# A hybrid decoder trunk: two attention units scored ahead of the last state output, the compressed scores on another semaphore, the second weight slice issued earlier

## The chip, the cores and the metric

The kernel runs on one core of one Trainium2 chip. The metric is device time in microseconds (us) of one execution, given as the median over several runs. The core has five engines that run their own instruction streams and meet through semaphores: PE (TensorE, matrix products; its weight loads are listed as PEld), DVE (VectorE), ACT (ScalarE), POOL (GpSimd) and SP (SyncE, which here only issues transfers). A suffix q (SPq) marks an engine's own queue of DMA issues. [...]

## The reference

Two layers over a sequence of 512 tokens of width 1024. What matters of it:

```python
for layer in range(DEPTH):                       # DEPTH = 2
    h = rms_norm(x, attn_norm[layer])
    proj = h @ w_in[layer]                       # 1024 x 2716
    (q_n, kv_n, g_n, z, xbc, dt_raw, q_f, k_f, v_f, f_f) = jnp.split(proj, split_pts, axis=-1)
    o_nsa = nsa_mixer(...)   # 4 heads: compressed, selected and window branches, gated
    o_ssd = ssd_mixer(...)   # 8 heads: causal conv, chunked state-space scan, gated RMS norm
    o_fox = fox_mixer(...)   # 4 heads: causal softmax with a forgetting bias
    x = x + jnp.concatenate([o_nsa, o_ssd, o_fox], axis=-1) @ w_out[layer]
    h = rms_norm(x, ffn_norm[layer])
    x = x + (swiglu(h, w1, w3, w2) if layer % 2 == 0 else moe_ffn(h, ...))   # top 2 of 8 experts

# inside ssd_mixer, chunks of 128 tokens, and its end
y = (y_diag + y_off) + xs * d_skip[:, None]
y = y * silu(z);  return rms_norm(y, norm_g)
# inside nsa_mixer, per block of queries
p_c = masked_softmax(q @ kc * scale)             # kc, vc: 31 compressed keys and values
out = gb[..., 0:1] * o_c + gb[..., 1:2] * o_s + gb[..., 2:3] * o_w
```

All data are float32.

## The kernel before, in words

**Exact products.** A float32 operand is split into a high part (ACT) and the low remainder (DVE), and each product is three matmuls (`three`, L933 to L935): high by high, high by low, low by high.

**One loop over the layers** on each engine holds everything, and each engine's order is the order in which the code is written. Engines meet by counted semaphores; there is no planner.

**Projection.** The columns of `w_in` come in seven slices (`W_IN`): j = 0 and 1 hold three channel units each (a unit is 128 channels by 512 tokens), j = 2 to 6 hold four token units each. SP loads slice j into `w_raw[j % 2]`, ACT splits it (`split_hi`, L1516), DVE takes the remainder (`split_lo`, L1938; a part of slice 0 is split elsewhere, on POOL and at L1980 and L2418), PE multiplies, ACT moves each unit's result away (L1524, `move_units`). A slot of `w_raw` is loaded again when the low parts of the slice in it are done.

**SP's queue.** In layer 0 SP issues x, the norm's gain and slice 0 (`load_w0`, L523). In both layers there follow 14 small loads of parameters (L566; a stack of rows that PE transposes at L972 is made of them), the initial rows of a slot table (`slot_rows`, L567), and then slice j = 1 and the others (L544). For layer 1, slice 0 is already loaded while layer 0's last dense chunks run, followed by the gain and by the `y_sb` loads (L625), rows of the output so far that DVE adds at L2428.

**State part (SSD).** Four chunks c of 128 tokens. ACT and DVE make a decay matrix (DVE's multiply is L2116), PE multiplies it into y in eight matmuls (L1100), state and old state are handled beside it (L1072 multiplies the old state), and DVE makes y in up to four steps: bank 5 times `e_acs` (L2132), two additions (L2147, L2148), and the gate (XH, L2152), which counts the semaphore `y_gated`. ACT squares the result for the norm (`square_y`, L1621). The compressed keys and values of NSA are also accumulated by PE in chunks 0 and 1; a block of five short DVE steps (here "the key block", L2124 to L2127 and L1918) copies them out and takes their mean square, in chunk 3, ahead of the last y. It counts `kc_ms`.

**Attention.** 48 units u: 16 of the FoX heads, in four groups of tokens, then 32 of the NSA heads (two branches) in four groups. Each goes through scores (PE, L1118 to L1122), a row maximum (DVE, L2188), an exponential (ACT, L1645), a turn (PE transposes, L1127), a copy of the turned probabilities `probT` (ACT at L1662 for the second and third group of either kind, else DVE at L2214), and weigh (PE, L1136). In one step of the loop PE issues scores(u), turn(u − 2) and weigh(u − 3). Three banks hold scores. `scores(2)` waits until the last y is gated, as it uses bank 5, and `scores(0)` waits for `kc_ms`.

**Compressed scores.** Per NSA group i, PE's `cmp_scores(i)` (L1147 to L1149) writes into bank 4, whose other half holds the weighed compressed values of group i − 1. DVE's `finalize` of a group reads them with its first multiply into `o_acc` (L2175), then takes four further steps up to the result in XH (L2179), which counts `o_read`. `cmp_scores(i)` waits for `o_read`.

**Behind it** follow the output projection, then the dense network of layer 0 (chunks of 256 columns, twice 11 of them, whose low parts DVE counts in `f_lo`, L2365) or the routed experts of layer 1.

## Time and profile before

| | |
|---|---|
| median of 3 runs | 2250.04 us (2249.13 to 2254.2) |
| the profiled execution | 2238.47 us, its span 2236.8 us |
| mean granted clock of PE | 0.958 |
| PE busy | 2070.0 us, 93% of the span, 10830 matmuls |
| PE weight loads busy | 1737.0 us, 78% (beside the matmuls) |
| DVE busy | 1321.7 us, 59% |
| ACT busy | 1087.4 us, 49% |
| POOL busy | 196.4 us, 9% |
| moved by DMA | 415.30 MB, 186 GB/s over the span |

The span runs from the first to the last instruction of the profiled execution; 1.67 us of that execution's time lie around it. That execution is 11.57 us shorter than the median of the timed runs. Engines work side by side, so their shares do not add up to the span; an engine's idle time matters only where another waits for it at the end. In a timeline, the bracket behind an instruction gives how long its engine had stood idle and what released it; of several waits that is the one that came last by the profile, and the weight load of a matmul can name another than the matmul.

### The profile page before, as it was taken

What the parts mean: (1) busy time and instruction counts of PE and PEld (TensorE: products, weight loads), DVE (VectorE), ACT (ScalarE), POOL (GpSimd) and SP (SyncE); (2) the same over time, 40 slices, a digit from 0 to 9 for tenths busy, and PEclk for the clock granted to TensorE, in tenths of its full rate; (3) what the DMA queues carried; (4) which work ended last, traced back from release to release, by engine and by line L of the source; (5) the groups of instructions that cost most, each with busy time, mean ns of one, the idle gap of its engine ahead of it and who ended that gap; (6) DMA issues with size and microseconds to landing.
All of it is one profiled execution on the core that took longest, in us unless ns stands there. A gap on an engine that the chain in (4) does not pass through costs nothing.

```text
span 2236.8 us, 30648 instructions
## 1 busy us (share of the span) xinstructions
PE 2070.0 (93%) x10830; PEld 1737.0 (78%) x10831; DVE 1321.7 (59%) x1458; ACT 1087.4 (49%) x1245; POOL 196.4 (9%) x204
## 2 busy tenths in 40 slices
PE   6988988999999799788879999999999999999996
PEld 5986887888888689577758788787878878788785
DVE  4446555444544353655478755788865587656654
ACT  3343434343434333543247644677754576545543
POOL 2122000000000003200220100101000010000000
PEclk9998899999999899899979999999999999999998
DMA  8120027755663530202359865799985498754752
GB/s 189 66 66 1 1 76 267 245 183 169 208 204 133 101 117 7 60 1 96 131 201 386 314 217 174 251 388 340 340 293 189 149 379 323 272 189 159 285 188 67
DMA packets 234503, 415.30 MB, mean 186 GB/s; under 512 B 30564, under 2 KB 114608, under 8 KB 234416
## 3 DMA queue, kind: packets, MB, share of 16 engines
q1 hardware_dynamic: 229168, 403.63, 53.1%
q0 software_dynamic: 5248, 10.54, 2.1%
q8 instruction: 51, 0.84, 0.2%
q14 instruction: 36, 0.29, 0.1%
HBM read 402.24 MB, written 16.87 MB: 187 GB/s over the span
## 4 chain that ended last, share of the span: by engine, by line
PE 75%; DVE 9%; issue 5%; DMA 5%; ACT 4%; SPq 1%; POOL 0%; DVEq 0%; ACTq 0%; POOLq 0%
PE bank L933 18%; PE bank L934 18%; PE bank L935 18%; DMA b_e_w<-in_moe_w_dram 4%; PE bank L1377 3%; PE bank L1378 3%; DVE b_e_w_lo L2456 2%; PE bank L1136 2%; PE bank L1401 2%; PE bank L1402 2%; ACT b_e_w_hi L1804 1%; PE bank L1127 1%; PE bank L1118 1%; DMA b_w_raw<-in_w_in_dram 1%; PE bank L1415 1%
## 5 line engine op out<-in xcount | busy, mean ns | idle before, releaser
L2456 DVE TENSOR_TENSOR b_e_w_lo<-b_e_w,b_e_w_hi 128x2048 fp32r<-128x2048 f32 (+1 forms) x194 | 406.0, 2109 | 86.4 <-ACT b_e_w_hi L1804 85.8
L1804 ACT ACTIVATE b_e_w_hi<-b_e_w 128x2048 fp32r<-128x2048 f32 (+1 forms) x192 | 339.0, 1770 | 109.4 <-PE bank L935 68.6
L933 PE MATMUL bank<-b_e_w_hi,b_e_xT 128*128 128x512 f32 (+1 forms) x768 | 292.9, 381 | 11.5 <-DVE b_e_part L2491 8.5
L935 PE MATMUL bank<-b_e_w_hi,b_e_xT 128*128 128x512 f32 (+1 forms) x768 | 288.0, 375 | 0.0
L934 PE MATMUL bank<-b_e_w_lo,b_e_xT 128*128 128x512 f32 (+1 forms) x768 | 287.9, 375 | 0.0
L2462 DVE TENSOR_TENSOR b_e_w_lo<-b_e_w,b_e_w_hi 128x2048 fp32r<-128x2048 f32 (+1 forms) x96 | 202.4, 2108 | 47.3 <-ACT b_e_w_hi L1810 47.2
L1810 ACT ACTIVATE b_e_w_hi<-b_e_w 128x2048 fp32r<-128x2048 f32 (+1 forms) x96 | 170.4, 1775 | 81.0 <-PE bank L935 62.1
L933 PE MATMUL bank<-b_w_hi,b_hT_hi 128*128 128x256 f32 (+2 forms) x576 | 180.8, 314 | 2.8 <-DVE b_hT_lo L1928 2.8
L933 PEld LDWEIGHTS bank<-b_e_w_hi,b_e_xT 128*128 128x128 f32 x768 | 145.8, 190 | 45.5 <-issue 10.9
L934 PE MATMUL bank<-b_w_lo,b_hT_hi 128*128 128x256 f32 (+2 forms) x576 | 181.0, 314 | 0.0
L935 PE MATMUL bank<-b_w_hi,b_hT_lo 128*128 128x256 f32 (+2 forms) x576 | 180.2, 313 | 0.0
L935 PEld LDWEIGHTS bank<-b_e_w_hi,b_e_xT 128*128 128x128 f32 x768 | 146.1, 190 | 26.1
L934 PEld LDWEIGHTS bank<-b_e_w_lo,b_e_xT 128*128 128x128 f32 x768 | 146.3, 190 | 24.3
L1377 PE MATMUL bank<-b_e_w_hi,b_e_xT 128*128 128x512 f32 (+1 forms) x384 | 144.2, 381 | 5.0 <-DVE b_e_gate L2498 3.5
L933 PE MATMUL bank<-b_e_w_hi,b_e_gT 128*128 128x512 f32 x352 | 138.1, 392 | 3.5 <-DVE b_e_gT L2483 3.5
L933 PE MATMUL bank<-b_f_w_hi,b_xT_hi 128*128 128x512 f32 x352 | 139.9, 397 | 1.4 <-DVE b_xT_lo L2370 1.4
L1378 PE MATMUL bank<-b_e_w_lo,b_e_xT 128*128 128x512 f32 (+1 forms) x384 | 141.1, 373 | 0.0
L935 PE MATMUL bank<-b_f_w_hi,b_xT_lo 128*128 128x512 f32 x352 | 137.8, 391 | 0.0
L934 PE MATMUL bank<-b_f_w_lo,b_xT_hi 128*128 128x512 f32 x352 | 137.7, 391 | 0.0
L935 PE MATMUL bank<-b_e_w_hi,b_e_gT 128*128 128x512 f32 x352 | 137.2, 390 | 0.0
L934 PE MATMUL bank<-b_e_w_lo,b_e_gT 128*128 128x512 f32 x352 | 137.1, 389 | 0.0
L2361 DVE TENSOR_TENSOR b_f_w_lo<-b_f_w,b_f_w_hi 128x2048 fp32r<-128x2048 f32 x22 | 50.4, 2291 | 121.8 <-ACT b_f_w_hi L1714 121.8
(430 smaller groups left out, 3972.2 us busy)
## 6 DMA issues: line engine op xcount, KB each, us to landing
b_e_w<-in_moe_w_dram SPq DMA_DIRECT2D x244, 1024.0 KB, 7.7
b_f_w<-in_ffn_w_dram SPq DMA_DIRECT2D x88, 512.0 KB, 5.1
b_e_w<-in_moe_w_dram SPq DMA_DIRECT2D x48, 512.0 KB, 4.2
b_f_w<-in_ffn_w_dram SPq DMA_DIRECT2D x22, 1024.0 KB, 4.9
b_w_raw<-in_w_in_dram SPq DMA_DIRECT2D x6, 1552.0 KB, 7.0
b_wo_raw<-in_w_out_dram SPq DMA_DIRECT2D x8, 1024.0 KB, 7.7
b_w_raw<-in_w_in_dram SPq DMA_DIRECT2D x4, 1560.0 KB, 12.0
b_w_raw<-in_w_in_dram SPq DMA_DIRECT2D x4, 1536.0 KB, 13.3
```

Of the source, the lines that this page charges most:

```text
L933: mm(dst, ah, bh, start=start, stop=False)
L934: mm(dst, ah, bl, start=False, stop=False)
L935: return mm(dst, al, bh, start=False, stop=stop)
L1136: last = mm(bank[6 + g % 2][:, place_:place_ + HD], probT[:, u % 2, tile[j]], proj[:, j, vcol:vcol + HD], start=j == 0, stop=j == i)
L1377: mm(b[:, 0:w], both, e_w13_hi[:, q, kk, 0:w], start=at[kk][0], stop=False)
L1378: mm(b[:, 0:w], both, e_w13_lo[:, q, kk, 0:w], start=False, stop=at[kk][1])
L1401: mm(bank[2 + half][:], both, e_w2_hi[:, r, kk, cs], start=at[kk][0], stop=False)
L1804: fn(e_w13_hi[:, q, :, 0:w], e_w13[:, q, :, 0:w], ACT.Copy).then_inc(f_hi, 1)
L1810: fn(e_w2_hi[:, r, 0:n], e_w2[:, r, 0:n], ACT.Copy).then_inc(f_hi, 1)
L2361: tt(f_w2_lo[:, s], f_w2[:, s], f_w2_hi[:, s].bitcast(F32), ALU.subtract).then_inc(f_lo, 1)
L2456: tt(e_w13_lo[:, q, :, 0:w], e_w13[:, q, :, 0:w], e_w13_hi[:, q, :, 0:w].bitcast(F32), ALU.subtract).then_inc(f_lo, 1)
L2462: tt(e_w2_lo[:, r, 0:n], e_w2[:, r, 0:n], e_w2_hi[:, r, 0:n].bitcast(F32), ALU.subtract).then_inc(f_lo, 1)
```

## The change

Three things are moved.

**The second slice of the projection's weights** gets a function of its own, `load_w1`, and a semaphore of its own, `w1_loaded`. In layer 0 it is issued right behind slice 0, ahead of the small loads. For layer 1 it is issued in layer 0, after a wait for the low parts of the last dense chunk and ahead of the `y_sb` loads. ACT waits for the new semaphore at j = 1.

**The scores of units 0 and 1** are issued in chunk 3 of the state part, ahead of the last y matmuls. The key block goes from chunk 3 to chunk 2. DVE takes bank 5 times `e_acs` and the maxima of the two units ahead of its wait for y, ACT takes their exponentials ahead of the last square. `scores(2)` waits for a new semaphore, `far_read`, which that multiply's end counts; the first weigh of groups 0 and 1 now waits for `y_gated`.

**The compressed scores** of groups 1 to 3 wait for `far_read` too, which finalize's first multiply into `o_acc` counts.

```diff
+        def load_w1(layer):
+            col, w = W_IN[1][:2]
+            sp.dma_start(w_raw[:, 1, :, 0:w], w_in_v[:, layer * KT:(layer + 1) * KT, col:col + w]
+                         ).then_inc(w1_loaded, 16)
...
                     with sp.If(layer < 1):
                         load_w0(0)
+                        load_w1(0)
                         sp.nop()
-                else:
+                elif j > 1:
...
                   load_w0(1)
                   load_g0(1)
+                  sp.wait_ge(f_lo, (PAIR - 1) * 3 + 2 + START)
+                  load_w1(1)
...
                 if c < NT - 1:
                     differences(c + 1)
+                else:
+                    pe.wait_ge(tr_lo, 15)
+                    pe.wait_ge(kc_ms, 1)
+                    scores(0)
+                    scores(1)
                 pe.wait_ge(ssd_m, c + 1)
...
-            pe.wait_ge(tr_out, len(read_by))
-            pe.wait_ge(tr_lo, 15)
-            pe.wait_ge(kc_ms, 1)
...
                 if u == 2:
-                    pe.wait_ge(y_gated, NT)
+                    pe.wait_ge(far_read, 1)
...
                 pe.wait_ge(pT_out_act if by_act[u] else pT_out_dve, nth_out[u])
+                if g < 2 and u == first_of[g]:
+                    pe.wait_ge(y_gated, NT)
...
                 if i == 0:
                     pe.wait_ge(kcT_lo, 1)
                 else:
-                    pe.wait_ge(o_read, NT + i)
+                    pe.wait_ge(far_read, 1 + i)
...
+                elif j == 1:
+                    act.wait_ge(w1_loaded, (layer + 1) * 16)
                 else:
-                    act.wait_ge(wraw_loaded[s], (j + 1) // 2 * 16)
+                    act.wait_ge(wraw_loaded[s], j // 2 * 16)
...
-            square_y(NT - 1)
-            act.wait_ge(y_squared, NT)
-            fn(gate_e[:], proj[:, :, C_G:C_G + 12], ACT.Exp, scale=-1.0).then_inc(gate_exp, 1)
...
+            act.wait_ge(xdt_ready, NT)
+            exps(0)
+            exps(1)
+            square_y(NT - 1)
+            act.wait_ge(y_squared, NT)
+            fn(gate_e[:], proj[:, :, C_G:C_G + 12], ACT.Exp, scale=-1.0).then_inc(gate_exp, 1)
...
-                    dve.wait_ge(ssd_y, c + 1)
+                if c == NT - 1:
+                    dve.wait_ge(kc_ms, 1)
+                    dve.wait_ge(scores_done, 1)
                 if c:
                     dve.wait_ge(y_gated, c)
                     link(tt(by_head(y_t[:]), by_head(bank[5][:]), bc(e_acs[:, c, :].unsqueeze(2), NS, HD), ALU.mult))
+                if c == NT - 1:
+                    dve.sem_inc(far_read, 1)
+                    maximum(0)
+                    maximum(1)
...
-                    for dst, src, br in ((o_acc[:], bank[4][:, 0:256], 0), (o_part[:], b[:, 0:256], 1)):
-                        ins = tt(heads_of(dst), heads_of(src), bc(coef[:, :, br].unsqueeze(2), NQ, HD), ALU.mult)
-                    link(ins)
+                    tt(heads_of(o_acc[:]), heads_of(bank[4][:, 0:256]), bc(coef[:, :, 0].unsqueeze(2), NQ, HD), ALU.mult
+                       ).then_inc(far_read, 1)
+                    link(tt(heads_of(o_part[:]), heads_of(b[:, 0:256]), bc(coef[:, :, 1].unsqueeze(2), NQ, HD), ALU.mult))
```

The order of PE's instructions at the end of the state part, before (L1072 is the old state's product, L1100 the last y, L1118 to L1122 the scores of a unit; the bracket names the semaphores waited for):

```order
L1072 MATMUL bank<-b_state,b_xcT 128x256 [waits state_ready]
L1072 MATMUL bank<-b_state,b_xcT 128x256 [waits pe_step]
L1100 MATMUL bank<-b_xdt_153,b_decay_165 128x64 [waits y_gated,ssd_m,xdt_ready]
L1100 MATMUL bank<-b_xdt_153,b_decay_165 128x64 x7
L1118 MATMUL bank<-b_kh_f,b_q_f 128x128 [waits kc_ms,tr_lo,tr_out]
L1119 MATMUL bank<-b_kl_f,b_q_f 128x128
L1121 MATMUL bank<-b_c_k,b_c_q 128x128
L1122 MATMUL bank<-b_causal_b,b_ident_b 128x128
L1118 MATMUL bank<-b_kh_f,b_q_f 128x128
L1119 MATMUL bank<-b_kl_f,b_q_f 128x128
L1121 MATMUL bank<-b_c_k,b_c_q 128x128
L1122 MATMUL bank<-b_causal_b,b_ident_b 128x128
L1118 MATMUL bank<-b_kh_f,b_q_f 128x128 [waits y_gated]
```

The same place after (L1097 is the old state's product, L1060 to L1064 the scores, L1130 the last y):

```order
L1097 MATMUL bank<-b_state,b_xcT 128x256 [waits state_ready]
L1097 MATMUL bank<-b_state,b_xcT 128x256 [waits pe_step]
L1060 MATMUL bank<-b_kh_f,b_q_f 128x128 [waits kc_ms,tr_lo,xdt_ready]
L1061 MATMUL bank<-b_kl_f,b_q_f 128x128
L1063 MATMUL bank<-b_c_k,b_c_q 128x128
L1064 MATMUL bank<-b_causal_b,b_ident_b 128x128
L1060 MATMUL bank<-b_kh_f,b_q_f 128x128
L1061 MATMUL bank<-b_kl_f,b_q_f 128x128
L1063 MATMUL bank<-b_c_k,b_c_q 128x128
L1064 MATMUL bank<-b_causal_b,b_ident_b 128x128
L1130 MATMUL bank<-b_xdt_153,b_decay_165 128x64 [waits y_gated,ssd_m]
L1130 MATMUL bank<-b_xdt_153,b_decay_165 128x64 x7
L1060 MATMUL bank<-b_kh_f,b_q_f 128x128 [waits far_read]
```

The scores of two units have moved from behind the last y to ahead of it, and the third unit's scores wait for `far_read` in place of `y_gated`.

The order of DVE's instructions in chunk 3, before (decay multiply, the key block of five steps, the four steps of y):

```order
L2116 TENSOR_TENSOR b_decay_165<-b_decay_165,bank 128x512 [waits ssd_exp,ssd_scores]
L2116 TENSOR_TENSOR b_decay_165<-b_decay_165,bank 128x512
L2124 COPY b_vc<-bank 31x64 [waits kc_done]
L2125 COPY b_kc_n<-bank 31x64
L2126 TENSOR_TENSOR b_kc_sq<-b_kc_n 31x64 [waits dve_step]
L2127 TENSOR_REDUCE b_ss_c<-b_kc_sq 31x1 [waits dve_step]
L1918 TENSOR_SCALAR b_ss_c<-b_ss_c 31x1 [waits dve_step]
L2132 TENSOR_TENSOR b_y_t<-bank,b_e_acs 128x512 [waits y_gated,ssd_y]
L2147 TENSOR_TENSOR b_y_t<-b_y_t,b_xs_d_155 128x512 [waits ssd_y,xdt_ready,dve_step]
L2148 TENSOR_TENSOR b_y_t<-bank,b_y_t 128x512 [waits dve_step]
L2152 TENSOR_TENSOR b_XH<-b_y_t,b_proj 128x512 [waits z_ready,dve_step]
```

The end of chunk 2 and chunk 3 after (L2143 is the decay multiply, L2161 the multiply out of bank 5, L2135 a maximum):

```order
L2143 TENSOR_TENSOR b_decay_149<-b_decay_149,bank 128x512 [waits ssd_exp,ssd_scores]
L2143 TENSOR_TENSOR b_decay_149<-b_decay_149,bank 128x512
L2151 COPY b_vc<-bank 31x64 [waits kc_done,ssd_new]
L2152 COPY b_kc_n<-bank 31x64
L2153 TENSOR_TENSOR b_kc_sq<-b_kc_n 31x64 [waits dve_step]
L2154 TENSOR_REDUCE b_ss_c<-b_kc_sq 31x1 [waits dve_step]
L1938 TENSOR_SCALAR b_ss_c<-b_ss_c 31x1 [waits dve_step]
L2161 TENSOR_TENSOR b_y_t<-bank,b_e_acs 128x512 [waits y_gated]
L2173 TENSOR_TENSOR b_state<-b_state,b_e_tot 64x256 [waits dve_step]
L2173 TENSOR_TENSOR b_state<-b_state,b_e_tot 64x256
L2176 TENSOR_TENSOR b_state<-b_state,bank 128x256 [waits dve_step]
```

...and then, in chunk 3:

```order
L2143 TENSOR_TENSOR b_decay_165<-b_decay_165,bank 128x512 [waits ssd_exp,ssd_scores]
L2143 TENSOR_TENSOR b_decay_165<-b_decay_165,bank 128x512
L2161 TENSOR_TENSOR b_y_t<-bank,b_e_acs 128x512 [waits y_gated,scores_done,kc_ms]
L2135 TENSOR_REDUCE b_neg_max<-bank 128x1 [waits dve_step,scores_done]
L2135 TENSOR_REDUCE b_neg_max<-bank 128x1 [waits scores_done]
L2180 TENSOR_TENSOR b_y_t<-b_y_t,b_xs_d_155 128x512 [waits ssd_y,xdt_ready]
L2181 TENSOR_TENSOR b_y_t<-bank,b_y_t 128x512 [waits dve_step]
L2185 TENSOR_TENSOR b_XH<-b_y_t,b_proj 128x512 [waits z_ready,dve_step]
```

The key block now stands in chunk 2 ahead of that chunk's y and state update, and in chunk 3 the first step of y and the two maxima stand ahead of the wait for `ssd_y`.

The head of SP's queue after the change, in layer 0 (L525 is slice 0, L531 slice 1, L575 the small loads):

```order
L525 DMA b_w_raw<-in_w_in_dram 128x8x384
L531 DMA b_w_raw<-in_w_in_dram 128x8x384
L548 UNCONDITIONAL_BRANCH
L575 ISA [waits setup_done]
L575 DMA b_stack<-in_ssd_conv_w_dram 24x128
L575 ISA
L575 DMA b_stack<-in_ssd_conv_b_dram 6x128
```

Before, slice 1 stood behind all small loads and the slot table's rows; the `ISA` row with `setup_done` is the wait ahead of the small loads.

## Rows read from the trace of the kernel before

**Rows 1.** The page's chain that ended last, shares of the span by engine.

```profile
PE 75%; DVE 9%; issue 5%; DMA 5%; ACT 4%; SPq 1%; POOL 0%; DVEq 0%; ACTq 0%; POOLq 0%
```

**Rows 2.** Timeline, layer 1: start, duration us, engine, line, operation, [idle before <-releaser].

```profile
780.30 2.77 ACT L1516 ACTIVATE b_w_hi<-b_w_raw 128x3072 fp32r<-128x3072 f32 x1 [15.92 <-DMA b_w_raw<-in_w_in_dram]
...
787.04 0.19 PEld L933 LDWEIGHTS bank<-b_hT_hi,b_w_hi 128*128 128x128 f32 x1 [5.37 <-DVE b_w_lo L1938]
787.07 0.58 PE L933 MATMUL bank<-b_hT_hi,b_w_hi 128*128 128x512 f32 x1 [4.96 <-DVE b_qcol L1994]
...
794.47 0.60 ACT L1524 ACTIVATE b_xbcT<-bank 128x512 f32<-128x512 f32 x1 [7.24 <-PE bank L935]
...
800.03 0.60 ACT L1524 ACTIVATE b_xbcT<-bank 128x512 f32<-128x512 f32 x1 [4.95 <-PE bank L935]
```

**Rows 3.** Timeline, DVE at the last dense chunk and at layer 1's start.

```profile
714.10 2.29 DVE L2365 TENSOR_TENSOR b_f_w_lo<-b_f_w,b_f_w_hi 128x2048 fp32r<-128x2048 f32 x1
...
747.37 0.69 DVE L2428 TENSOR_TENSOR b_XH<-bank,b_y_sb 128x512 f32<-128x512 f32 x1 [6.04 <-PE bank L935]
```

**Rows 4.** Timeline, start of layer 0.

```profile
16.24 5.50 SPq L544 DMA_DIRECT2D b_w_raw<-in_w_in_dram  x1
...
21.43 0.37 PE L972 MATMUL bank<-b_ident,b_stack 66*128 66x66 f32 x1 [0.38 <-DMA b_router_sb<-in_moe_router_dram]
...
25.54 0.79 PE L933 MATMUL bank<-b_hT_hi,b_w_hi 128*128 128x512 f32 x1 [3.73 <-DVE b_hT_lo L1928]
...
37.07 2.77 ACT L1516 ACTIVATE b_w_hi<-b_w_raw 128x3072 fp32r<-128x3072 f32 x1 [15.38 <-DMA b_w_raw<-in_w_in_dram]
```

**Rows 5.** Windows: stretch us, length, busy by engine, PEclk, DMA share, GB/s.

```profile
10.00:14.00 4.00, 1.81 (x9) 1.81 (x10) 2.63 (x5) 2.42 (x5) 2.97 (x5) 1.00 1.06 386
```

**Rows 6.** Timeline, end of layer 0's state part.

```profile
197.64 0.48 PE L1072 MATMUL bank<-b_state,b_xcT 64*128 64x256 f32 x1
...
199.56 0.68 DVE L2116 TENSOR_TENSOR b_decay<-b_decay,bank 128x512 f32<-128x512 f32 x1
...
200.94 0.44 PE L1100 MATMUL bank<-b_xdt,b_decay 128*128 128x64 f32 x1 [1.85 <-DVE b_decay L2116]
...
201.61 0.14 DVE L1918 TENSOR_SCALAR b_ss_c<-b_ss_c 31x1 f32<-31x1 f32 x1
...
204.62 0.69 DVE L2132 TENSOR_TENSOR b_y_t<-bank,b_e_acs 128x512 f32<-128x512 f32 x1 [2.86 <-PE bank L1100]
...
207.52 0.63 ACT L1621 ACTIVATE b_y_sq<-b_XH 128x512 f32<-128x512 f32 x1 [7.12 <-DVE b_XH L2152]
207.54 0.47 PE L1118 MATMUL bank<-b_kh_f,b_q_f 128*128 128x128 f32 x1 [1.41 <-DVE b_XH L2152]
...
210.33 0.31 PE L1136 MATMUL bank<-b_proj,b_probT 128*128 128x64 f32 x1
```

**Rows 7.** Tile o_acc with XH's finalize: who waited, us and times.

```profile
  PE bank L1147: 5.7, 6
```

**Rows 8.** Timeline, three compressed blocks of layer 0: probability copy, next weigh.

```profile
254.88 0.38 ACT L1662 ACTIVATE b_probT<-bank 128x256 f32<-128x256 f32 x1
...
256.20 0.31 PE L1136 MATMUL bank<-b_proj,b_probT 128*128 128x64 f32 x1
...
273.07 0.48 ACT L1662 ACTIVATE b_probT<-bank 128x384 f32<-128x384 f32 x1
...
273.74 0.22 PE L1136 MATMUL bank<-b_proj,b_probT 128*128 128x64 f32 x1
...
289.66 0.68 DVE L2214 COPY b_probT<-bank 128x512 f32<-128x512 f32 x1
...
291.12 0.22 PE L1136 MATMUL bank<-b_proj,b_probT 128*128 128x64 f32 x1
```

**Rows 9.** Windows of equal work, layers 0 and 1.

```profile
254.80:271.82 17.02, 16.27 (x96) 14.17 (x95) 6.97 (x19) 7.62 (x26) 0.00 (x0) 0.70 0.00 1
995.10:1009.56 14.46, 13.45 (x95) 11.48 (x95) 6.97 (x19) 7.47 (x26) 0.00 (x0) 0.88 0.01 1
```

More of the change, by code:

```diff
@@ L382, in build_program @@
     slots_known, route_step = sem("slots_known"), sem("route_step")
+    far_read = sem("far_read")
     f_loaded = [[sem(f"f_loaded{s}_{part}") for part in range(3)] for s in range(2)]
@@ L415, in build_program @@
     x_loaded = [keep(f"x_loaded{i}") for i in range(NT)]
+    w1_loaded = keep("w1_loaded")
     scattered, slots_loaded, x_gathered, y_added = (keep("scattered"), keep("slots_loaded"), keep("x_gathered"),
@@ L1038, in _, with scores @@
                 pe.wait_ge(sem_, count)
+            def scores(u):
+                g, i, h, keys, _, _ = att[u]
+                n = (i + 1) * P
+                if u == 2:
+                    pe.wait_ge(far_read, 1)
+                b = bank[s_bank[u % 3]]
+                q_, kh, kl = (q_f[:, h], kh_f[:, h], kl_f[:, h]) if keys is None else (
+                    q_n[:, h], kh_n[:, keys - 4], kl_n[:, keys - 4])
+                mm(b[:, 0:n], q_[:, tile[i]], kh[:, 0:n], start=True, stop=False)
+                mm(b[:, 0:n], q_[:, tile[i]], kl[:, 0:n], start=False, stop=False)
+                if keys is None:
+                    mm(b[:, 0:n], c_q[:, tile[i]], c_k[:, h, 0:n], start=False, stop=False)
+                mm(b[:, n - P:n], ident_b[:], causal_b[:], start=False, stop=True).then_inc(scores_done, 1)
             def differences(c):
@@ L1104, in _ @@
                     c_times_b(c + 1)
-            pe.wait_ge(tr_out, len(read_by))
-            pe.wait_ge(tr_lo, 15)
-            pe.wait_ge(kc_ms, 1)
-            def scores(u):
-                g, i, h, keys, _, _ = att[u]
-                n = (i + 1) * P
-                if u == 2:
-                    pe.wait_ge(y_gated, NT)
-                b = bank[s_bank[u % 3]]
-                q_, kh, kl = (q_f[:, h], kh_f[:, h], kl_f[:, h]) if keys is None else (
-                    q_n[:, h], kh_n[:, keys - 4], kl_n[:, keys - 4])
-                mm(b[:, 0:n], q_[:, tile[i]], kh[:, 0:n], start=True, stop=False)
-                mm(b[:, 0:n], q_[:, tile[i]], kl[:, 0:n], start=False, stop=False)
-                if keys is None:
-                    mm(b[:, 0:n], c_q[:, tile[i]], c_k[:, h, 0:n], start=False, stop=False)
-                mm(b[:, n - P:n], ident_b[:], causal_b[:], start=False, stop=True).then_inc(scores_done, 1)
             def turn(u):
@@ L1164, in _ @@
             for u in range(NU + 4):
-                if u < NU:
+                if 2 <= u < NU:
                     scores(u)
@@ L1646, in exps @@
                    accum_out=total).then_inc(exp_done, 1)
+            act.wait_ge(xdt_ready, NT)
[4 more added lines that the diff above has]
+            fn(gate_e[:], proj[:, :, C_G:C_G + 12], ACT.Exp, scale=-1.0).then_inc(gate_exp, 1)
             for u in range(NU + 4):
-                if u < NU:
+                if 2 <= u < NU:
                     exps(u)
@@ L2110, in _, with maximum @@
                    bc(cols[:, at:at + CMP_STRIDE].unsqueeze(1), CMP_BLK, CMP_STRIDE), ALU.add).then_inc(pe_added, 1)
+            def maximum(u):
+                n = (att[u][1] + 1) * P
+                dve.wait_ge(scores_done, u + 1)
+                total(neg_max[:, u % 8:u % 8 + 1], bank[s_bank[u % 3]][:, 0:n], AX.X, ALU.max, negate=True
+                      ).then_inc(max_ready, 1)
             for c in range(NT):
@@ L2120, in _ @@
                     dve.wait_ge(ssd_new, c + 1)
-                else:
+                if c == NT - 2:
                     dve.wait_ge(kc_done, 1)
@@ L2184, in _ @@
             for u in range(NU + 5):
-                if u < NU:
-                    n = (att[u][1] + 1) * P
-                    dve.wait_ge(scores_done, u + 1)
-                    total(neg_max[:, u % 8:u % 8 + 1], bank[s_bank[u % 3]][:, 0:n], AX.X, ALU.max, negate=True
-                          ).then_inc(max_ready, 1)
+                if 2 <= u < NU:
+                    maximum(u)
                 if u == 4:
```

## Prediction

> **What bounds the kernel now.** I read the chain of waits first: 75% of it is PE, 9% DVE and 5% DMA [rows 1]. So an edit pays only where PE stands still, or runs at its lower clock, on that chain. The timeline then shows three such places, one per edit. All working is in the profiled execution's own time, 2238.47 us (span 2236.8 and 1.67 around it). It lies 11.57 us, 0.5%, under the median of the timed runs, 2250.04; I carry the difference that I forecast over to that median. A difference under 0.2%, 4.5 us, is one that a measurement of this kernel can't tell from none.
>
> The first place is layer 1's projection. PE's first matmul of channel unit 3 starts at 787.07 after 4.96 us idle, so units 0 to 2 ended at 782.11. The matmul's releaser is named qcol, but the weight load of the same matmul, at 787.04, names the low part of the weights, which is the true one: ACT began to split slice 1 at 780.30, after 15.92 us of waiting for its DMA [rows 2]. The second place is the end of the state part: PE waits 1.85 us for the decay multiply ahead of the last y (L1100), then 1.41 us for the gated y (XH) ahead of scores(2) [rows 6]. The third is the compressed scores: PE at L1147 waits for DVE's whole finalize six times, 5.7 us in all [rows 7].
>
> **Early second slice, layer 1.** ACT was free 15.92 us before 780.30, that is from 764.38. With the slice there, ACT has split it by 764.38 + 2.77 = 767.15. DVE's half followed ACT's by 787.04 − (780.30 + 2.77) = 4.0 us, so it is done near 771.1, 11 us before PE needs it at 782.11. PE runs on. What that is worth shows in ACT's move of unit 3's result: it begins at 794.47, and the next unit's 5.56 us later, at 800.03 [rows 2]. Without the gap it comes 5.56 us and about 0.05 us of hand-over behind 782.11, at 787.72. Gain 794.47 − 787.72 = 6.75 us: 4.96 of waiting, and 1.8 because unit 3 itself took 794.47 − 787.07 = 7.40 us instead of 5.56, as PE came out of the gap at its lower clock.
>
> The added wait: SP now stands until the DVE split of the last dense chunk is done, 714.10 + 2.29 = 716.4. Behind it are queued this slice and the y_sb loads. Their first reader runs at 747.37 [rows 3], which leaves them 31 us to land, so I cost this at nothing. Without that cover it would cost what they come late. The later slices move up in the queue, and wait for freed buffers, as before. Bounds of this edit: 4.96 (the wait alone) to 6.75; I take 6.75, as a PE that doesn't stop keeps the spacing of 5.56.
>
> **Early second slice, layer 0.** Before, it is issued at 16.24 and split from 37.07, 20.8 us later, yet PE never waits for it here: its unit 3 comes at about 25.5 + 3 × 5.56 = 42. The gain is 0. The danger is the reverse: it now stands on SP's queue ahead of fifteen small loads, whose landing PE's transpose at 21.43 waits for (0.38 us). That transpose takes 0.37 us and PE's first projection matmul starts at 25.54 for another reason, the low part of h [rows 4]. So the small loads may land up to 25.54 − 0.37 = 25.2 and cost nothing. The slice is 128 × 3072 × 4 bytes, 1.57 MB; at the 386 GB/s that the bulk loads reach [rows 5] it is 4.1 us. If the small loads move back by all of it they land at 25.5, 0.3 us too late. I take 0, since SP is still issuing small loads while the slice moves, so that part of the 4.1 us lies beside their issue; bounds 0 and 0.3, and a far one among the rivals.
>
> The row says that a transfer can be long in the queue: 1.57 MB took 20.8 us from issue to use [rows 4], not 4.1. [...]
>
> **Scores ahead of the last y, each layer.** The block for the compressed keys (vc, kc_n, its mean) ran on DVE behind the decay multiply (two of 0.68 from 199.56, so to 200.85) until 201.61 + 0.14 = 201.75, beneath PE's last y matmuls, 200.94 to about 204.6: it was free. Now it stands in chunk 2 between the decay multiply and the state update, where DVE has no gap, so L1072, at 197.64 before, comes at about 198.6 (+0.96 with hand-over). It ends at 199.09 before (200.94 − 1.85), 200.05 after. The two scores cost PE 206.13 − 204.6 = 1.5 us (their end is 207.54 − 1.41); I take 1.6: to 201.65. The decay multiply ends at 201.8. So the scores fill the 1.85 us in which PE waited. Then y runs from 201.9 for its 3.65 us to 205.5. Of the four DVE steps behind y, (207.54 − 204.62)/4 = 0.73 each, one is already done and three remain: gated y at 207.7, against 207.5 before. Nothing is won there. But scores(2) no longer waits for it (it follows y on PE at 205.5), and the maxima and exps of units 0 and 1 are done beneath y. Between gated y and the first weigh stand ACT's square (0.63), its mean on DVE (0.14, as at 201.61), maximum(2) and the probability copy (0.3 each, an estimate: a 128x512 copy takes 0.68 [rows 8], these are a quarter as wide), with hand-overs 1.6: the weigh at 209.3 instead of 210.33 [rows 6]. Gain 1.0 us. Layer 1 runs the same loop, and I take the same for it: 2.0. What is late next is DVE, not PE. The tr_out wait that goes cost nothing, since PE has waited for the same count in chunk 0.
>
> Bounds: −0.96 per layer (the key block's delay, nothing won) and +2.85 (PE keeps its full clock through y, whose matmuls would then take 1.8 us less than 3.65). The 1.0 is the middle, from the order of events with the half clock that the row shows.
>
> **Compressed scores, each layer.** They now wait for o_acc, the first multiply that reads their bank, four DVE steps earlier. That removes each of the six waits. What follows decides: the next weigh needs its probability copy too. Around the first, the copy ends at 254.88 + 0.38 = 255.26 and the weigh starts at 256.20: 0.94 us to be had. Around the second, 273.07 + 0.48 = 273.55 against 273.74: 0.19, and 0.15 with hand-over. Around the third, 289.66 + 0.68 = 290.34 against 291.12: 0.78, or 0.7 [rows 8]. Together 1.75 us in layer 0. In layer 1 the same work runs at a better clock, 14.46 us against 17.02 [rows 9]: 1.75 × 14.46/17.02 = 1.5. Sum 3.25; bounds 0 and 5.7.
>
> **Sum.** 6.75 + 0 + 2.0 + 3.25 = 12.0 us: 2238.47 becomes 2226.5, and the median 2250.04 becomes 2238.0.
>
> **The rivals.**
> *The clock rises further.* The stretch from 254.80 and its like from 995.10 hold the same work; at a granted clock of 0.70 it takes 17.02 us, at 0.88 14.46 [rows 9]. Counted as a mix of full and half clock these are 10.2 and 3.5 us at the lower level, so 6.7 us cost 2.56, 0.38 each; without any it would be 13.1. PE came out of its 4.96 us gap at the lower level [rows 2], so fewer waits may keep it up: 3.9 in layer 0, 1.3 in layer 1, and 1.85 more at each state end, 8.9 in all. Against it: my own sum leaves PE waiting for DVE between scores(2) and the first weigh, so a stop like the old one stays there. Three quarters of it, 7 us: 2231.
> *The moved work takes back its gains.* DVE is what both edits in the attention part lean on. If the key block's 0.96 and the copies that already limit the second compressed wait use up all 5.25 us, the slice alone is left: 2243.3. For it speaks that gated y comes no earlier in my own sum.
> *The gap doesn't close,* because qcol, which the matmul's row names, holds PE. Then 5.25 remain: 2244.8. The weight load's row speaks against it [rows 2].
> *Slower: the small loads in layer 0 starve PE at the start.* If they are held behind the slice as long as it was held behind them, 20.8 us, they land at 21.43 + 20.8 = 42.2, and PE starts at 42.6 instead of 25.54: 17.1 lost against 12.0 won, 2255. It decides from a landing at 25.2 on, and outweighs everything else from 25.2 + 12.0 = 37.2. Against it: what made the slice wait was small loads, and the slice itself is quick [rows 5].
>
> **How the numbers follow.** Forecast 2238.0 (own range 2234 to 2242): 0.46. Clock: 0.24. Moved work: 0.17. Gap stays: 0.08. Starved start: 0.05. The range 2229 to 2246 holds the forecast, the clock case to three quarters of its full size and some more, and the two weak ones, and leaves out the starved start and the ends. Faster by over 0.2%, below 2245.5: 0.46 + 0.24, nine tenths of 0.17 and half of 0.08, 0.89, less 0.02 for the bounds of unknown costs: 0.87. Slower 0.04 (four fifths of the starved start), the rest, 0.09, the same.
>
> **What would show it.** In the profile after: no idle PE ahead of layer 1's unit 3, its split by ACT near 764, unit moves 5.56 us apart; layer 0's first projection matmul at 25.5, and PE's wait at the small transpose under 4.1 us; y_sb issued near 717 with no wait ahead of its reader; scores of units 0 and 1 between L1072 and y, the first weigh 1 us earlier; compressed scores with no wait for finalize. A first projection matmul after 26, a wait for y_sb, or a state end that is longer than before would make me wrong.

## The result, and the profile after

The changed kernel takes 2227.43 us (median of 4 runs, 2223.11 to 2228.99), the kernel before 2252.12 us (4 runs, 2249.13 to 2258.36): a ratio of 0.9887, with a 95% interval of 0.9864 to 0.9910. That is 24.7 us, faster, as forecast, but twice the 12.0 us that the prediction worked out, and 1.6 us below the low end of its range.

The chain of waits hardly changed its shares; the row that answers to [rows 1] in the profile after:

```profile
PE 76%; DVE 9%; issue 5%; DMA 5%; ACT 4%; POOL 1%; DVEq 0%; ACTq 0%; SPq 0%; POOLq 0%
```

**Layer 1's second slice** [rows 2]. Timeline of the profile after, ACT's split of the slice (L1532) and its moves of the results of units 3 and 4 (L1540):

```profile
758.31 2.76 ACT L1532 ACTIVATE b_w_hi<-b_w_raw 128x3072 fp32r<-128x3072 f32 x1
...
781.69 0.60 ACT L1540 ACTIVATE b_xbcT<-bank 128x512 f32<-128x512 f32 x1 [1.82 <-PE bank L946]
787.25 0.60 ACT L1540 ACTIVATE b_xbcT<-bank 128x512 f32<-128x512 f32 x1 [4.95 <-PE bank L946]
```

The split has no wait ahead of it, and the units follow each other 5.56 us apart. Between the first reader of y_sb, 747.37 before and 741.12 after, and unit 3's move, 794.47 before and 781.69 after, the changed kernel gains (794.47 − 781.69) − (747.37 − 741.12) = 6.5 us. The same timeline at that reader and at SP's issue of the slice (L531):

```profile
710.19 0.37 SPq L531 DMA_DIRECT2D b_w_raw<-in_w_in_dram  x1
...
741.12 0.69 DVE L2458 TENSOR_TENSOR b_XH<-bank,b_y_sb 128x512 f32<-128x512 f32 x1 [6.05 <-PE bank L946]
```

The reader waits for PE, as before (6.04 us in [rows 3]), not for its transfer.

**Layer 0's start** [rows 4]. Timeline after: the split of the slice, the small transpose (L983) and the first projection matmul (L944):

```profile
21.65 2.75 ACT L1532 ACTIVATE b_w_hi<-b_w_raw 128x3072 fp32r<-128x3072 f32 x1
...
22.30 0.37 PE L983 MATMUL bank<-b_ident,b_stack 66*128 66x66 f32 x1 [1.18 <-DMA b_router_sb<-in_moe_router_dram]
...
25.54 0.79 PE L944 MATMUL bank<-b_hT_hi,b_w_hi 128*128 128x512 f32 x1 [2.87 <-DVE b_hT_lo L1948]
```

The small loads came 0.87 us later (22.30 against 21.43), not 4.1, and PE's first projection matmul starts at the same 25.54.

**The state end** [rows 6]. Two timelines, first of a second trace of the kernel before (L1100 the y matmuls of chunks 2 and 3, L1118 scores(2), L1136 the first weigh), then of the changed kernel (L1130 y, L1097 the old state, L1060 scores, L1150 weigh):

```profile
199.52 0.22 PE L1100 MATMUL bank<-b_xdt,b_decay 128*128 128x64 f32 x1
...
205.51 0.45 PE L1100 MATMUL bank<-b_xdt,b_decay 128*128 128x64 f32 x1 [1.84 <-DVE b_decay L2116]
...
212.12 0.47 PE L1118 MATMUL bank<-b_kh_f,b_q_f 128*128 128x128 f32 x1 [1.42 <-DVE b_XH L2152]
...
214.91 0.31 PE L1136 MATMUL bank<-b_proj,b_probT 128*128 128x64 f32 x1
```

```profile
198.75 0.22 PE L1130 MATMUL bank<-b_xdt,b_decay 128*128 128x64 f32 x1
...
201.95 0.48 PE L1097 MATMUL bank<-b_state,b_xcT 64*128 64x256 f32 x1 [0.35 <-DVE b_state L2176]
...
203.33 0.33 PE L1060 MATMUL bank<-b_kh_f,b_q_f 128*128 128x128 f32 x1
...
205.20 0.47 PE L1130 MATMUL bank<-b_xdt,b_decay 128*128 128x64 f32 x1 [0.83 <-DVE b_decay L2143]
...
212.52 0.47 PE L1150 MATMUL bank<-b_proj,b_probT 128*128 128x64 f32 x1 [1.78 <-DVE b_probT L2244]
```

From chunk 2's y to the first weigh it is 214.91 − 199.52 = 15.39 us before and 212.52 − 198.75 = 13.77 after. In both layers of both traces of the kernel before that distance is 15.38 or 15.39 us, and with the edit alone it is 13.78 and 13.79: 1.6 us gained in each layer. The stop of 1.84 us ahead of the last y is now one of 0.35 and one of 0.83 us.

The first and the last of these places sum to 6.5 + 3.2 us, which leaves 15 of the 24.7 us for the compressed scores and for what lies elsewhere. The mean granted clock, a share of the higher of the two levels that the traces show (the windows wholly at the lower one read 0.50, as 201.33:202.33 of the kernel before), says where to look: 0.960 in the four runs of the changed kernel, 0.951 on average in 29 runs of the kernel before. The two profiled executions alone differ by less: 2238.47 − 2228.99 = 9.5 us.

### The profile page after: what moved, and what is told of

The parts are those of the page before. It is cut to its first block, busy times and chain, and to the rows that moved or that the text cites. A ratio compares the mean times of both kernels' runs of the same rounds, so it can differ in the third digit from the quotient of the medians.

```text
span 2227.2 us, 30652 instructions
## 1 busy us (share of the span) xinstructions
PE 2070.3 (93%) x10830; PEld 1735.8 (78%) x10831; DVE 1319.9 (59%) x1458; ACT 1087.8 (49%) x1245; POOL 193.8 (9%) x204
## 4 chain that ended last, share of the span: by engine, by line
PE 76%; DVE 9%; issue 5%; DMA 5%; ACT 4%; POOL 1%; DVEq 0%; ACTq 0%; SPq 0%; POOLq 0%
PE bank L944 18%; PE bank L945 18%; PE bank L946 18%; DMA b_e_w<-in_moe_w_dram 5%; PE bank L1391 3%; PE bank L1392 3%; PE bank L1150 2%; DVE b_e_w_lo L2486 2%; PE bank L1415 2%; PE bank L1416 2%; PE bank L1139 1%; DVE b_e_w_lo L2492 1%; ACT b_e_w_hi L1824 1%; PE bank L1060 1%; PE bank L1130 1%
## 5 line engine op out<-in xcount | busy, mean ns | idle before, releaser
L944 PE MATMUL bank<-b_e_w_hi,b_e_xT 128*128 128x512 f32 (+1 forms) x768 | 292.7, 381 | 11.4 <-DVE b_e_part L2521 8.6
L944 PE MATMUL bank<-b_w_hi,b_hT_hi 128*128 128x256 f32 (+2 forms) x576 | 180.8, 314 | 3.1 <-DVE b_hT_lo L1948 3.1
L944 PEld LDWEIGHTS bank<-b_e_w_hi,b_e_xT 128*128 128x128 f32 x768 | 146.4, 191 | 45.1 <-issue 10.4
L944 PE MATMUL bank<-b_e_w_hi,b_e_gT 128*128 128x512 f32 x352 | 138.1, 392 | 3.4 <-DVE b_e_gT L2513 3.4
L944 PE MATMUL bank<-b_f_w_hi,b_xT_hi 128*128 128x512 f32 x352 | 139.9, 397 | 1.4 <-DVE b_xT_lo L2400 1.4
```

The source lines that it names most:

```text
L944: mm(dst, ah, bh, start=start, stop=False)
```

## The experiments

They were run in three sets of four (1 to 4, 5 to 8, 9 to 12). Each set had a chip of its own and its own runs of the kernel before on that chip, 29, 24 and 21 of them, to which its ratios refer.

**1. The kernel before again.** No edit.

> The kernel before, unchanged, as a yardstick and for a second trace of it. Theory 1 (the profiled execution at 2238.5 us was a usual one, and the timed runs at 2249 to 2258 come from another chip or moment): its trace shows lower-clock stretches like the first trace's, in the attention part of layer 0 about 33 us of them, and a span within 3 us of 2237. Theory 2 (that execution was a lucky one, the lower clock usually covers more of the attention parts or the start): span 2245 to 2256, with 20 to 40 us more at the lower clock. Ratio 1.000 within its interval by both.

Measured: 2249.75 us (12 runs, 2240.40 to 2256.01), ratio 0.9996 (0.9980 to 1.0011). Its trace has a span of 2252.3 us and a mean clock of 0.950, against 2236.8 and 0.958 in the profile that the prediction read. Theory 2 holds: that execution was an uncommonly quick one, quicker than every one of the 86 runs of the kernel before in the three sets (2240.40 to 2260.17 us), and its clock was among the highest of them (0.945 to 0.958). At a granted clock of 0.951 a run spends about 2 × 0.049 × 2250 = 220 us at the lower level, at 0.958 about 188; [rows 9] give 0.38 us for each, so the 32 us are worth about 12 us, an estimate, and the profiled execution lay 11.57 us under the median. The two traces agree: by their clocks 188 and 225 us at the lower level, with spans that differ by 15.5 us.

**2. The early fetch alone.**

```diff
+                        load_w1(0)
...
+                  sp.wait_ge(f_lo, (PAIR - 1) * 3 + 2 + START)
+                  load_w1(1)
...
+                elif j == 1:
+                    act.wait_ge(w1_loaded, (layer + 1) * 16)
```

> The kernel before plus only the early fetch of the second weight slice in both layers. Theory 1 (the waits add up, each as sized): 6.75 us faster, ratio 0.9970, all of it ahead of layer 1's unit 3; layer 0's start unchanged. Theory 2 (the clock makes the rest): 6 to 8 us here, 0.9965 to 0.9973, and the remainder of the 24.7 us appears with the attention edits. Theory 3 (the early fetch is what was undersized): 15 us or more, ratio at most 0.9933.

Measured: 2245.76 us against 2250.37, ratio 0.9968 (0.9949 to 0.9987), 7.2 us by the ratio. The first two theories hold, as both 0.9970 and their range lie in the interval, and the third falls: the early fetch was sized rightly.

**3. The state-end edit alone.** The diff of the change without `load_w1` and with `cmp_scores` waiting for `o_read` as before.

> The kernel before plus only the scores of two units ahead of the last y (with the key block in chunk 2), without the early fetch and without the shorter wait of the compressed scores. Theory 1: 2.0 us faster, ratio 0.9991. Theory 2 (clock): 5 to 12 us faster, ratio 0.9947 to 0.9978, with fewer us at the lower clock between 160 and 320 us. Rival (the key block eats it): 0 to 2 us slower.

Measured: 2236.70 us (6 runs, 2234.93 to 2243.08), ratio 0.9946 (0.9931 to 0.9961), 12.2 us, with a mean clock of 0.956 over its runs. Theory 1 fails by a factor of six, and the rival falls. Theory 2 holds in the size, the direct 2 × 1.6 us included; 12.2 is just above the 12 that it allowed. By the mean clocks its runs spend 22 us less at the lower level (199 against 221), an estimate of 8.4 us at 0.38 each.

**4. The shorter wait of the compressed scores alone.** Finalize's first multiply counts `far_read`, as in the change; the wait:

```diff
-                    pe.wait_ge(o_read, NT + i)
+                    pe.wait_ge(far_read, 0 + i)
```

> The kernel before plus only the shorter wait of the compressed scores. Theory 1: 3.25 us faster, ratio 0.9986. Theory 2 (clock): 6 to 12 us faster, ratio 0.9947 to 0.9973, with the lower-clock stretch near 255 to 265 us gone. Rival (the probability copy bounds the weigh anyway): 0 to 1 us.

Measured: 2245.82 us, ratio 0.9978 (0.9966 to 0.9991), 5.0 us, which holds the 3.25 in its interval and doesn't part theories 1 and 2 by the time; the rival's 0 to 1 us falls. The stretch that theory 2 expected to go is still there: layer 0's trace is at the lower level from 254 to 261 us (0.57 over 254:262). The waits of PE in layer 0's attention, 216 to 312 us, in the second trace of the kernel before and then in this one:

```profile
PE bank L1147 <- DVE b_XH L2179: 2.9, 3, 1.2
PE bank L1136 <- ACT b_probT L1662: 2.4, 4, 1.4
```

```profile
PE bank L1137 <- ACT b_probT L1663: 4.1, 6, 1.4
...
PE bank L1137 <- DVE b_probT L2215: 0.3, 1, 0.3
```

Three waits of 2.9 us are gone, and 2.0 us come back at the weighs (4.1 + 0.3 against 2.4), which now wait for their probability copies: 0.9 us net in this layer, where the prediction had 1.75.

The three ratios alone make 0.32 + 0.54 + 0.22 = 1.08%, the whole change 1.13%: the edits add up within their intervals, and the state end is the largest.

**5. The state-end edit with the old stop behind y.** The third experiment with one line changed back:

```diff
                 if u == 2:
-                    pe.wait_ge(far_read, 1)
+                    pe.wait_ge(y_gated, NT)
```

> The state-end edit alone (early fetch and compressed wait as before), but scores(2) wait for the last gated y again, so PE stops there as it did. Theory 1 (the lower clock covers less of the attention part because PE no longer stops between the last y and the first weigh): most of b_only's 12 us is gone, 0 to 4 us faster than before, ratio 0.998 to 1.000, mean granted clock 0.950 to 0.952. Rival (the gain comes from the two units' maxima and exponentials being done early, which gives DVE and ACT a lead through the attention part): still 9 to 13 us faster, ratio 0.994 to 0.996, clock near 0.956.

Measured: 2237.33 us, ratio 0.9951 (0.9931 to 0.9970), mean clock 0.956. Theory 1 as stated falls: PE's stop between the last y and the first weigh doesn't matter. The distance from chunk 2's y to the first weigh is 14.36 us here, in both layers. The rival, a lead of DVE and ACT from the two units' early maxima and exponentials, forecast just this time and clock, and no run takes the lead away by itself. The traces speak against a lead that lasts: with the state-end edit alone PE waits 1.37 and 0.62 us for ACT's copies of units 5 and 6 of layer 0, with 1.44 and 0.62 us before.

**6. The key block alone in chunk 2.**

```diff
-                else:
+                if c == NT - 2:
                     dve.wait_ge(kc_done, 1)
                     ...
                     mean(ss_c[:], HD, kc_ms)
+                if c == NT - 1:
                     dve.wait_ge(ssd_y, c + 1)
```

> Only the key block is moved to chunk 2, nothing else. By the prediction's bound it delays each state end by 0.9 us: 1.8 us slower, ratio 1.0008. If it changes where the clock falls as well, 3 to 8 us either way with a mean clock off 0.951 by more than 0.002.

Measured: 2248.79 us, ratio 0.9999 (0.9980 to 1.0018). The distance is 15.9 us in both layers, 0.5 more than before, not 0.96; in the time it can't be seen (the interval holds the expected 1.0008 too).

**7. Idle work in the stops behind y.** The kernel before with transposes of the identity into a bank that nobody reads then:

```diff
                 if u == 2:
+                    for _ in range(6):
+                        tr(bank[3][:, tile[0]], ident[:], ident[:])
                     pe.wait_ge(y_gated, NT)
...
+                if u == 0:
+                    for _ in range(2):
+                        tr(bank[3][:, tile[0]], ident[:], ident[:])
                 pe.wait_ge(exp_done, u + 1)
```

> The kernel before with eight idle transposes on PE per layer (six while it waits for the last gated y, two while it waits for the first exponential), written to a bank nobody reads then; no wait is shortened. Theory 1 (PE's stop at the state end is what brings the lower clock behind it): faster although work is added, 4 to 9 us, ratio 0.996 to 0.998, mean clock 0.953 to 0.956. Rival (the clock does not follow these stops): 0 to 1 us slower, clock 0.951.

Measured: 2251.77 us, ratio 0.9997 (0.9979 to 1.0016), mean clock 0.950. The rival holds: filling these stops gains nothing, as leaving the first of them open lost nothing in experiment 5, so they aren't the cause. In the traces without the state-end edit the lower clock begins ahead of them, inside the stop in front of the last y or at its end, 0.2 to 1.8 us behind its start.

**8. The change without the state-end edit.** The edits of experiments 2 and 4 together.

> The changed kernel without its state-end edit: early fetch plus shorter compressed wait. If the edits add up by their single runs (7.2 and 4.9 us), 12.1 us faster, ratio 0.9946, which leaves 12.6 us of the whole change's 24.7 to the state-end edit. If the clock's gain needs all three, it is 8 us or less, ratio 0.9965 or more.

Measured: 2240.22 us, ratio 0.9954 (0.9936 to 0.9972), 10.4 us. The interval, 6.3 to 14.4 us, holds both the 12.1 of the two alone and the 8 of the other case, so it doesn't part them. The rest of the change's 24.7 us, some 14, is the state end's, near its 12.2 alone.

**9. Idle work in the stop ahead of the last y.** This is the stop that the state-end edit fills with scores. The kernel before, with nothing else changed:

```diff
+                for _ in range(16 if c == NT - 1 else 0):
+                    tr(bank[7][:, tile[3]], ident[:], ident[:])
                 pe.wait_ge(ssd_m, c + 1)
```

> The kernel before with sixteen idle transposes per layer on PE (0.11 us each at full clock, 1.76 us) while it waits 1.85 us for the decay multiply ahead of the last y; no wait is shortened. [...] Theory 4 (that stop brings the first lower-clock stretch, and with it the place of the second one): the stretch begins later or not at all, 3 to 10 us faster, ratio 0.9955 to 0.9985. Rival (the low activity of the state part's small matmuls brings it, not the stop): within 2 us of before, or slower by up to 2 where the fill runs at half clock.

Measured: 2238.67 us (10 runs, 2232.01 to 2246.71), ratio 0.9953 (0.9934 to 0.9971), 10.6 us, mean clock 0.957: theory 4 holds, just above the 10 us that it allowed, and its rival's time falls. Sixteen useless transposes in each layer make the kernel faster by nearly as much as the state-end edit. Its timeline, with L1102 the last y, L1120 scores(2) and L1138 the first weigh:

```profile
200.88 0.32 PE L1102 MATMUL bank<-b_xdt,b_decay 128*128 128x64 f32 x1
...
205.84 0.33 PE L1120 MATMUL bank<-b_kh_f,b_q_f 128*128 128x128 f32 x1 [2.14 <-DVE b_XH L2154]
...
208.63 0.31 PE L1138 MATMUL bank<-b_proj,b_probT 128*128 128x64 f32 x1
```

The sixteen transposes take 1.97 us in layer 0 (ten and four of them 1.25 and 0.60 in experiment 10, so 0.11 us for each further one, at a granted clock of 1.00). The first matmul of the last y takes 0.32 us where it took 0.45: y runs at the higher clock, and the distance from chunk 2's y to the first weigh is 13.70 us, 1.7 less than before, though the wait for the gated y is longer, 2.14 us for 1.42. The lower level begins 12.0 us behind chunk 2's y in both layers. In the other traces, all of them and both layers but for one state end of experiment 11, it begins 4.7 to 6.0 us behind it, with the stop of 1.84 us or, in the kernels with the state-end edit, with stops of 0.35 to 0.83 us. So this run shows that idle work here keeps the clock and is worth 10.6 us. It doesn't show that the stop as such brings the fall: the sixteen transposes also make PE's work there denser, and the rival's reason, the small matmuls of the state part, stays possible.

**10. Idle work in the two stops after the first weigh.** PE waits 1.44 and 0.62 us for the copies of units 5 and 6, 7 to 11 us behind the first weigh. In the first trace of the kernel before, with the first weigh at 210.33:

```profile
218.76 0.66 PE L1136 MATMUL bank<-b_proj,b_probT 128*128 128x64 f32 x4 [1.44 <-ACT b_probT L1662]
220.92 1.11 PE L1136 MATMUL bank<-b_proj,b_probT 128*128 128x64 f32 x4 [0.62 <-ACT b_probT L1662]
```

The edit:

```diff
+                for _ in range({5: 10, 6: 4}.get(u, 0)):
+                    tr(bank[7][:, tile[3]], ident[:], ident[:])
                 pe.wait_ge(pT_out_act if by_act[u] else pT_out_dve, nth_out[u])
```

> The kernel before with ten and four idle transposes on PE while it waits for the copies ahead of weigh of units 5 and 6 (1.44 and 0.62 us), 7 to 11 us behind the first weigh. Theory 4 (the second lower-clock stretch of 3.4 to 10 us, which the kernels with the state-end edit mostly lack, is brought by these two stops): it is gone in both layers, 2 to 6 us faster, ratio 0.9973 to 0.9991. Rival: no change, ratio 0.9995 to 1.0005.

Measured: 2241.53 us (12 runs), ratio 0.9955 (0.9937 to 0.9974), 10.1 us, mean clock 0.955. The direction is theory 4's, the size above what it expected. In the trace the second stretch is gone in both layers, though a later one, 37 us behind layer 0's first weigh, is 13.6 us long where the kernel before had one of 10.2 at 44.

What experiments 9 and 10 share with the state-end edit is seen in the ten us that begin 10 us behind the first weigh of layer 0. One row of the windows of each trace (length, busy time of each engine, granted clock third from the end): the kernel before twice, the early fetch with the compressed scores, the key block alone, idle work behind y; then the state-end edit alone, with the old stop, and the whole change; then idle work ahead of y and at units 5 and 6:

```profile
220.33:230.33 10.00, 9.41 (x39) 8.18 (x40) 3.21 (x9) 3.88 (x12) 0.00 (x0) 0.52 0.01 2
```

```profile
224.91:234.91 10.00, 9.37 (x58) 7.99 (x57) 4.07 (x10) 5.44 (x17) 0.00 (x0) 0.83 0.01 2
```

```profile
220.31:230.31 10.00, 9.42 (x40) 8.19 (x40) 3.20 (x9) 3.88 (x12) 0.00 (x0) 0.52 0.01 2
```

```profile
224.80:234.80 10.00, 9.41 (x39) 8.18 (x40) 3.20 (x9) 3.88 (x12) 0.00 (x0) 0.52 0.01 2
```

```profile
223.74:233.74 10.00, 9.38 (x47) 8.12 (x47) 3.25 (x9) 4.44 (x15) 0.00 (x0) 0.66 0.01 2
```

```profile
220.85:230.85 10.00, 9.36 (x69) 7.51 (x68) 4.74 (x12) 6.08 (x18) 0.00 (x0) 1.00 0.01 2
```

```profile
219.13:229.13 10.00, 9.38 (x58) 7.95 (x57) 4.07 (x10) 5.43 (x17) 0.00 (x0) 0.83 0.01 2
```

```profile
222.52:232.52 10.00, 9.36 (x70) 7.50 (x68) 4.56 (x11) 6.27 (x20) 0.00 (x0) 1.00 0.01 2
```

```profile
218.63:228.63 10.00, 9.24 (x68) 7.44 (x67) 4.76 (x11) 6.09 (x19) 0.00 (x0) 1.00 0.00 1
```

```profile
219.75:229.75 10.00, 9.80 (x73) 7.96 (x72) 4.85 (x12) 6.01 (x18) 0.00 (x0) 1.00 0.01 2
```

PE is busy 9.2 to 9.8 us in each, but gets through 39 to 58 matmuls in the first five and 58 to 73 in the others (a few of the 73 are idle ones). A second stretch at the lower clock, behind the one at the state end, stands in each of the first five, short in the second (0.83); it is absent in four of the others and short in one. In layer 1 the like windows of the first five read 1.00, 0.66, 0.50, 1.00 and 0.66, those of the others 1.00, 1.00, 0.83, 1.00 and 1.00, so it is a matter of how often. The early fetch alone (0.83 and 0.66) and the compressed scores alone (0.51 and 0.53) go with the first five. A stretch at 0.52 instead of 1.00 holds 9.6 us at the lower level, 3.6 us of time by [rows 9], an estimate.

The window of the attention part of layer 0 as a whole, in the second trace of the kernel before, with the state-end edit alone, and with idle work ahead of y, shows the same: 0.84 against 0.92 and 0.91. (The three windows begin 1.1, 5.2 and 7.4 us behind the first weigh, so the first holds more of the first stretch; taken from 6 to 106 us behind it they read 0.85, 0.91 and 0.90.)

```profile
216.00:320.00 104.00, 92.37 (x632) 80.56 (x632) 59.79 (x144) 46.30 (x132) 3.55 (x2) 0.84 0.09 31
```

```profile
216.00:320.00 104.00, 92.18 (x695) 81.27 (x696) 60.13 (x140) 45.31 (x128) 3.55 (x2) 0.92 0.12 42
```

```profile
216.00:320.00 104.00, 92.98 (x683) 81.67 (x683) 57.70 (x136) 44.59 (x125) 3.55 (x2) 0.91 0.12 42
```

PE stands still for 11.6, 11.8 and 11.0 of the 104 us and does 632, 695 and 683 matmuls in them: with the state-end edit it waits as long as before, and works faster.

**11. The changed kernel with idle work in its remaining stops.** Six transposes ahead of the last y, seven ahead of the first weigh, and those of experiment 10.

> The changed kernel with idle transposes on PE in its remaining stops of the state end and of units 5 and 6: six ahead of the last y (0.83 us), seven ahead of the first weigh (1.78 us), ten and four as above. Theory 4: 2226.7 becomes 2218 to 2224, ratio against before 0.986 to 0.988. Rival: 2226 to 2230, ratio 0.989 to 0.991, as the fill costs what it runs over.

Measured: 2227.50 us, ratio 0.9903 (0.9885 to 0.9920), so no better than the change itself (0.9887). The rival holds. In layer 0 of its trace the lower level begins at 200.0 us, amid the scores of units 0 and 1, with no stop of PE over 0.35 us in the 5 us before; two rows of its windows:

```profile
198.07:199.87 1.80, 1.74 (x8) 1.01 (x9) 1.73 (x3) 0.00 (x0) 0.00 (x0) 1.00 0.00 0
200.07:206.00 5.93, 5.93 (x32) 5.93 (x31) 2.78 (x7) 1.53 (x6) 0.00 (x0) 0.50 0.00 0
```

In layer 1 it begins only 0.6 us behind the first weigh (947.5 us against 946.85). So in layer 0 of this run the clock fell without a stop over 0.35 us ahead of it.

**12. The changed kernel with the idle work of experiment 10 alone.**

> The changed kernel with the fill of units 5 and 6 alone. Its stops there fall at full clock in one state end of two and were followed by a 3 us stretch at the lower clock; theory 4 expects that gone: 0 to 3 us faster than the changed kernel, 2224 to 2227, ratio 0.988 to 0.990. Rival: up to 2 us slower, as the fill costs 2.9 us wherever PE is at the lower clock and does not wait there.

Measured: 2225.86 us, ratio 0.9896 (0.9872 to 0.9919): the interval holds the changed kernel's ratio, and no gain on it can be told, though theory 4's 0.988 to 0.990 holds as well. The 10.1 us that the fill gives to the kernel before it doesn't give here.

## Why the prediction was wrong, point by point

*What bounds, and the three places:* right. Each was a stop of PE, and each is gone or shorter.

*Early second slice, layer 1:* forecast 6.75, 6.5 in the trace and 7.2 (by the ratio) alone. The weight load's row, and not the matmul's, named the true releaser. The cover of the added wait held: y_sb's reader waits for PE alone.

*Early second slice, layer 0:* 0, as forecast. The working was too dark for the small loads: 0.87 us later, where it had up to 4.1. That the whole 4.1 could be lost was an estimate of mine; the trace shows a fifth of it. In both traces the DMA moves 370 to 420 GB/s from 6 us on, until about 14.1 us before and 18.2 after, 4.1 longer. But SP issues the last load that the transpose waits for (router_sb) at 14.77 before and 16.82 after, so most of the slice's time lay beside the issue of the small loads, as the prediction took it for its 0.

*Scores ahead of the last y:* this is the step that failed. The order of events was right, and its direct part was 1.6 us a layer for 1.0; the key block, at 0.5 for 0.96, makes most of that difference. But the term was 2.0 with bounds of −1.9 and 5.7, and the edit alone is worth 12.2. What is left beyond 3.2 us is 9 us, and the mean clocks of experiment 3 account for about 8.4 of it. The prediction asked about the clock only within y, and its path ended at the first weigh. It priced PE's 1.85 us stop ahead of y as waiting that scores could fill; experiment 9 shows that idle work in that stop, which shortens no wait, is worth 10.6 us, as the last y and the units after the first weigh then run at the higher level for longer.

*Compressed scores:* right in kind, 3.25 against 5.0 with an interval of 2.0 to 7.7 us, but in part by luck. In layer 0 the waits themselves gave 0.9 net, half of the 1.75: the weighs took more of it back than the three copies in [rows 8] said. The mean clock of that run's executions was 0.9535 for 0.9508, some 12 us less at the lower level, so most of the 5.0 us can be clock as well.

*Carrying the difference over to the median:* the second failure, and it hid the first. The profiled execution was 11.57 us quicker than the median, and I took the difference as one that every run would show. Those 11.57 us lie in the very quantity that the change moves: that run held about 32 us less at the lower clock than the usual run. So the profile showed less of the clock's cost than there was to win. The page's clock of 0.958 was there; what was missing was a second run to set it against.

*The rival of the clock* named the right quantity, at 0.24, and its 2231 was the nearest of the five to the measured 2227.4. Its size came from the same lucky profile, so even its full 8.9 us over the forecast's 12.0, 2229, stayed short. What the prediction held against it, a stop that stays ahead of the first weigh, didn't count: experiments 5 and 7 show no time for such a stop. By the runs' mean clocks the whole change took 220 − 2 × 0.040 × 2227 = 42 us off the lower level; at 0.38 that is about 16 of the 24.7 us, an estimate, and the rest, 8.7, stands beside 4.96 us of PE's gap and 3.2 of the state end. The other rivals fell: nothing starved at the start, the gap closed, and the moved work took back only a part (2.0 of the 2.9 us of the compressed waits in layer 0, and the key block's 0.5).

**What stays open.** In experiment 9 the last y keeps the higher clock, in the changed kernel it doesn't (its first matmul takes 0.47 us): there the gain comes from the second stretch, behind the first weigh, which the edit shortens or removes. Experiment 10 shows that idle work in the stops of units 5 and 6 removes that stretch, and the state-end edit leaves those stops in layer 0 nearly as they were (1.37 and 0.62 us). Why the clock then mostly doesn't fall there is not shown. The traces point at the place of the first fall. It stays 4.7 to 6.0 us behind chunk 2's y, with the edit or without, while the edit brings the first weigh nearer. Counted from the first weigh backwards, by windows of 0.1 us, the 20 state ends of the ten traces without idle work ahead of y or at units 5 and 6 sort by it: a fall 8.1 to 8.9 us ahead leaves no second stretch (4 of 4, all with the edit), 9.1 to 9.5 a short one (4 of 4), 9.7 to 10.5 a long one (10 of 10, none with the edit), and 10.6 and 11.1 again none (2 of 2). In experiment 10 the falls lie 10.4 and 9.8 us ahead and no stretch follows, so there the idle work made the difference. No run moved the place of the fall alone, so this is argued from the traces and not shown.

## What to carry to other kernels

Work in a stop of PE can be worth more than the stop's length: idle work in the one ahead of the last y gave 10.6 us here, for 2 × 1.84. So look in the windows at the granted clock of the ten us behind a stop, and price those at both levels. A cheap test is to fill the stop with useless transposes: here the kernel got faster though the last y began no sooner (5.95 us behind chunk 2's y in layer 0, for 5.99), at a mean clock of 0.957 for 0.950, which points at the clock. Real work moved into the stop can then pay more than its wait, as it did here (12.2 us for 3.2), though here the fall of the clock itself stayed where it was. Before a sum is carried from a profiled execution to a median, compare the two times and ask which quantity made them differ; here it was the one that the change moved.

## What the hardware showed that was not expected

Idle work can pay: sixteen transposes per layer, 1.97 us of them in layer 0's trace, made the kernel 0.47% faster (0.9934 to 0.9971), and fourteen elsewhere 0.45%. All 16 stops of 1.84 us ahead of the last y went with a fall to the lower level, and idle work in them put it off by 6 to 7 us. The stops of 1.44 and 0.62 us were followed by it in 14 of the 20 state ends counted above, not in all (the window 964.90:974.90, in layer 1 of the first trace of the kernel before, reads 1.00). And in experiment 11 the level fell without a stop over 0.35 us.

The same kernel on the same chip took between 2240.40 and 2256.01 us in the 41 runs of the first set, with mean clocks from 0.946 to 0.958. In the two traces of the kernel before the same ten us of layer 0 read 0.52 and 0.83: the lower level fell in different places, and one trace is one draw.
